# Conv A with its weights and casts prepared in pairs, and the sample KV caches loaded into the rotating weight slots

## The chip, the cores and the metric

The kernel runs as one program on 8 cores of one Trainium2 chip. Each core has its own slice of the batch and runs the same instructions; the cores don't talk to each other. The metric is device microseconds of the slowest core. Before the change the median of two runs is 5410.89 us (5409.32 to 5412.47).

## The reference, cut to what matters

One inference step of a two-layer decoder trunk, for a prompt (2048 tokens per core) and for samples (16 sequences of 4 tokens per core), with the same weights. Two parts of a layer are touched.

```
# mixer A: causal depthwise convolution of width 31, then a LayerNorm over channels
a, new_a = causal_dwconv(a_val * jax.nn.sigmoid(a_gate), buf_a, conv_a_w, conv_a_b)
y_a = jax.nn.silu(layernorm(a, ln_a_g, ln_a_b)) @ w_a_out
# memory cross-attention, 4 heads, 256 memory tokens; samples have a cached K and V of their own
q = (rmsnorm(x, g_xattn) @ w_q).reshape(n, t, X_HEADS, X_HEAD_DIM)
s = jnp.einsum('nthd,nmhd->nhtm', q, mem_k)
p = jax.nn.softmax(s * (X_HEAD_DIM ** -0.5), axis=-1)
o = jnp.einsum('nhtm,nmhd->nthd', p, mem_v).reshape(n, t, D_MODEL)
x = x + o @ w_xo
```

For the prompt the memory's K and V are computed once in a prologue; for each sample and layer they are read from `cache_mem_k` and `cache_mem_v` (one sample's K and V of a layer are 1 MB each as f32 in memory, 512 KB each as bf16 on the core).

## The kernel before, in words

A core works on five tiles of tokens one after the other, each through both layers. Tiles 0 to 2 hold 512 prompt tokens. Tiles 3 and 4 hold 256 prompt tokens and 8 samples of 4 tokens (N = 288). So conv A runs in ten stages (six of prompt tiles, four of sample tiles), and the sample attention in four.

Inside a layer the stages come in the order norm, A (gated linear unit and conv), B, C, D (with history buffers for the samples: st_a, st_b, st_d, loaded by SP's queue), merge of the four mixers with gates, w_mix_out, attention (w_q, scores, w_xo), FFN (w_up, conv, w_down). Weights are streamed anew in every layer of every tile. `load_w` (L303 to L308) takes the next of `NSLOT` = 5 buffers `WS`, in rotation, and issues the transfer on POOL's queue; the transfer casts f32 to bf16. A load waits until PE has read what lay in that slot five takes earlier. The class `Prog` keeps one list of instructions per engine; each engine runs its list in order, and the waits are worked out from the names of what an instruction reads and writes. So an instruction that waits holds up everything behind it on its engine.

Conv A (L535 to L557) works on four groups of 128 channels. For each group ACT casts the padded input to bf16 (L537, into block S0), POOL builds 31 diagonal 128x128 matrices in a weight slot (L543), PE multiplies them with 31 shifted views of the input and accumulates in one PSUM bank (through the helper `mm`, L299; in a sample tile 31 for the prompt segment and 31 for the samples), and ACT evicts the sum with its bias (L556, into S2). All four steps of a group are written before those of the next. Then `ln_stats` reads the four results of S2 on ACT.

In the attention of a sample tile the two halves of w_q are loaded and multiplied (L730 to L735), then the prompt segment is done with K and V of the prologue, then the samples one by one (L760 to L782). For sample si POOL issues the loads of K and V (L766, L767) into block S3 or S4, in turn; PE computes 16 small score matmuls, ACT the exponentials (L774), PE 16 small matmuls with V. The loads of sample si into a block wait until PE is done with sample si-2. Behind the last of these loads POOL's queue has the loads of w_xo, then those of w_up. The blocks S3 and S4 serve the mixers before and the FFN afterwards.

Of the kernel before, what the change touches and what calls it, by code (L numbers as in the profile page):

```python
# [8 lines left out]
AF = mybir.ActivationFunctionType  # L9
# [178 lines left out]
def build_program(tile_sel=None, nlayers=NL):  # L188
# [52 lines left out]
    with st:  # L241
# [238 lines left out]
        def layer(tc, l):  # L480
# [54 lines left out]
            for c in range(4):  # L535
                ub = SBb[0][:, c * 2 * BLK: c * 2 * BLK + ELA]
                P.op("act", lambda e, c=c, ub=ub: e.copy(ub, SB_[1][:, c * BLK: c * BLK + ELA]),  # L537
                     reads=[sq_(1, c)], writes=[sq_(0, c)])
                sl_ = cnt["slot"] % NSLOT
                cnt["slot"] += 1  # L540
                dw = WS[sl_][:, 0:31 * 128].rearrange("p (k j) -> p k j", k=31)
                wofs = l * PPL + PPO["conv_a_w"] + c * 31
                P.op("pool", lambda e, dw=dw, wofs=wofs: e.tensor_tensor(out=dw, in0=IDENT[:, :].unsqueeze(1).broadcast_to([128, 31, 128]),  # L543
                                                                         in1=PPt[:, wofs:wofs + 31].unsqueeze(2).broadcast_to([128, 31, 128]),
                                                                         op=ALU.mult),
                     reads=["ident", "pp"], writes=[f"ws{sl_}"])
                pb = next_ps()
                for sg in segs:
                    LA = 30 + sg.T
                    ubs = ub[:, sg.ebase(30):sg.ebase(30) + sg.S * LA]  # L550
                    if sg.S == 1:
                        ubv = lambda k, ubs=ubs, sg=sg: ubs[:, k:k + sg.T]
                    else:
                        ubv = lambda k, ubs=ubs, sg=sg: ubs.rearrange("p (s j) -> p s j", s=sg.S)[:, :, k:k + sg.T]
                    mm(fseg(sg, PS[pb][:, 0:N]), [(dw[:, k, :], ubv(k)) for k in range(31)], reads=[f"ws{sl_}", sq_(0, c)], psreg=f"ps{pb}")
                P.op("act", lambda e, pb=pb, c=c: e.activation(flat(tc, 2, c), PS[pb][:, 0:N], AF.Identity, bias=ppc(l, "conv_a_b", c)),  # L556
                     reads=[f"ps{pb}", "pp"], writes=[sq_(2, c)])  # L557
# [178 lines left out]
            for sg in segs:  # L736
# [20 lines left out]
                else:  # L757
                    ETS = STAT[1].bitcast(BF16)[:, 0:8 * n].rearrange("p (a x) -> p a x", a=8)
                    psc = next_ps()
                    pso = next_ps()  # L760
                    for si in range(sg.S):
                        s = sg.s0 + si
                        blk = 3 + (si % 2)
                        kv = SBb[blk][:, 0:2048].rearrange("p (j m) -> p j m", j=8)
                        vv = SBb[blk][:, 2048:4096].rearrange("p (c f) -> p c f", c=2)
                        P.dma("pool", lambda e, s=s, kv=kv: e.dma_start(out=kv, in_=ckT[l, s]), key=f"kv_S{blk}", writes=sblk(blk))  # L766
                        P.dma("pool", lambda e, s=s, vv=vv: e.dma_start(out=vv, in_=cvN[l, s]), key=f"kv_S{blk}", writes=sblk(blk))  # L767
                        for h in range(4):
                            for mc in range(2):
                                col = (h * 2 + mc) * n + si * TS  # L770
                                mm(PS[psc][:, col:col + TS],
                                   [(kv[:, 2 * h + dc, mc * 128:(mc + 1) * 128], bf8(0, 2 * h + dc, N)[:, c0 + si * TS:c0 + (si + 1) * TS]) for dc in range(2)],
                                   reads=sblk(blk) + [bf8r(0, 2 * h)], psreg=f"ps{psc}")
# [3 lines left out]
                        for j in range(8):  # L777
# [4 lines left out]
                               reads=sblk(blk) + ["stat1"], psreg=f"ps{pso}")  # L782
# [216 lines left out]
```

How the kernel before makes its waits and increments, by code:

```python
                def body(eng):  # L122
                    for i, o in enumerate(self.ops[engname]):
                        for t in o["waits"]:
                            s, v = resolve(t)
                            eng.wait_ge(s, v)
                        if o["kind"] == "w":
                            continue
                        inst = o["fn"](eng)
                        if o["kind"] == "d":
                            inst.then_inc(dsems[o["key"]], 16)
                        elif o["signal"]:
                            s, v = resolve(("e", engname, i))
                            inst.then_inc(s, 1)
```

## Time and profile before

| | |
|---|---|
| median of the runs | 5410.89 us |
| the profiled execution | 5431.27 us |
| its span on the slowest core (core 5) | 5429.6 us |
| spans of the eight cores | 5356.0 to 5429.6 us |
| PE busy (matmuls) | 3361.3 us, 62% |
| DVE, ACT, POOL busy | 2020.7, 1741.6, 843.0 us |
| queue of the POOL loads | 487.89 MB, 74.8% of the time of 16 DMA engines |
| mean granted TensorE clock | 0.807 to 0.816 of full speed |

The profile shows one execution, on the core that took longest; a time in it is counted from the first instruction. "Busy" leaves out the time in which an engine waits or only issues a transfer. An arrow `<-` names what ended the idle time before an instruction.

### The profile page before, as it was taken

What the parts mean: (1) busy time and instruction counts of PE and PEld (TensorE: products, weight loads), DVE (VectorE), ACT (ScalarE), POOL (GpSimd) and SP (SyncE); (2) the same over time, 40 slices, a digit from 0 to 9 for tenths busy, and PEclk for the clock granted to TensorE, in tenths of its full rate; (3) what the DMA queues carried; (4) which work ended last, traced back from release to release, by engine and by line L of the source; (5) the groups of instructions that cost most, each with busy time, mean ns of one, the idle gap of its engine ahead of it and who ended that gap; (6) DMA issues with size and microseconds to landing.
All of it is one profiled execution on the core that took longest, in us unless ns stands there. A gap on an engine that the chain in (4) does not pass through costs nothing.

```text
span 5429.6 us, 56893 instructions; the slowest of 8 cores (5356.0 to 5429.6 us)
## 1 busy us (share of the span) xinstructions
PE 3361.3 (62%) x17752; PEld 1728.4 (32%) x17752; DVE 2020.7 (37%) x3635; ACT 1741.6 (32%) x4160; POOL 843.0 (16%) x682
## 2 busy tenths in 40 slices
PE   3787777767687775777777743555264345453445
PEld 1333333323233332333332332333143233332333
DVE  2335334614462363337243612252234312341225
ACT  1314332623263243325231621152114221241125
POOL 2101301120121112011200120022012200130011
PEclk7888889888898998888888875777577667677768
DMA  8677757856695876688657979898979699999999
GB/s 147 86 100 87 79 81 108 96 95 92 94 105 78 116 84 86 84 117 94 74 80 95 100 79 63 126 142 80 59 111 152 81 64 112 131 98 68 95 133 107
DMA packets 890471, 526.02 MB, mean 97 GB/s; under 512 B 389312, under 2 KB 853824, under 8 KB 889792
## 3 DMA queue, kind: packets, MB, share of 16 engines
q0 software_dynamic: 723088, 487.89, 74.8%
q1 hardware_dynamic: 167088, 34.49, 6.8%
q8 instruction: 149, 2.44, 0.2%
q14 instruction: 146, 1.20, 0.1%
HBM read 991.74 MB, written 18.44 MB: 186 GB/s over the span
## 4 chain that ended last, share of the span: by engine, by line
PE 37%; DMA 20%; ACT 16%; DVE 13%; issue 7%; SPq 5%; ACTq 1%; DVEq 0%; POOL 0%; POOLq 0%
PE PS L299 37%; DMA WS<-w_in 9%; DVE S L841 4%; SPq L461 3%; ACT S L835 3%; ACT S L825 3%; DMA S<-st_b 2%; DVE HB L428 2%; ACT SQ L417 2%; DMA S<-cvN 2%; DVE GS L749 2%; DMA WS<-w_xo 2%; ACT S L834 1%; DVE S L662 1%; DMA WS<-w_mv 1%
## 5 line engine op out<-in xcount | busy, mean ns | idle before, releaser
L299 PE MATMUL PS<-HB,WS 128*128 128x512 bf16 (+1 forms) x9280 | 1933.7, 368 | 757.8 <-DMA WS<-w_in 213.1
L299 PEld LDWEIGHTS PS<-HB,WS 128*128 128x128 bf16 x9280 | 959.7, 105 | 1691.1 <-issue 939.4
L299 PE MATMUL PS<-S,WS 128*128 128x512 bf16 (+3 forms) x4264 | 738.8, 336 | 399.0 <-DVE S L850 180.8
L841 DVE SCALAR_TENSOR_TENSOR S<-S,PP 128x256 f32<-128x256 f32 (+1 forms) x1232 | 654.7, 532 | 202.7 <-ACT S L835 110.6
L299 PEld LDWEIGHTS PS<-S,WS 128*128 128x128 bf16 x4264 | 397.6, 102 | 740.0 <-issue 456.9
L307 POOL DMA_DIRECT2D WS<-w_in x160 | 141.1, 882 | 1974.1 <-PE PS L299 1969.0
L697 ACT ACTIVATE GS<-PS 128x512 f32<-128x512 f32 (+1 forms) x320 | 167.4, 524 | 730.6 <-PE PS L299 715.8
L299 PE MATMUL PS<-SQ,ONES 128*128 128x512 bf16 (+1 forms) x440 | 153.6, 524 | 376.0 <-ACT SQ L417 259.9
L417 ACT ACTIVATE SQ<-XT 128x4096 bf16<-128x4096 f32 (+1 forms) x35 | 105.7, 3021 | 865.6 <-DVE XT L721 755.9
L813 POOL DMA_DIRECT2D WS<-w_up x220 | 192.5, 886 | 959.3 <-PE PS L299 905.9
L721 DVE TENSOR_TENSOR XT<-XT,PS 128x512 f32<-128x512 f32 (+1 forms) x240 | 142.7, 595 | 509.3 <-PE PS L299 509.3
L825 ACT ACTIVATE S<-PS,PP 128x512 f32<-128x512 f32 (+1 forms) x440 | 305.8, 695 | 80.5 <-PE PS L299 80.0
L543 POOL TENSOR_TENSOR WS<-IDENT,PP 128x3968 bf16<-128x3968 f32 x40 | 272.3, 6823 | 305.9 <-PE PS L299 305.9
L703 DVE TENSOR_TENSOR GS<-PS,GS 128x512 f32<-128x512 f32 (+1 forms) x240 | 143.6, 598 | 444.8 <-ACT GS L697 265.7
L299 PE MATMUL PS<-YIN,WS 128*128 128x512 bf16 (+1 forms) x1280 | 304.3, 364 | 2.3 <-DVE S L700 2.3
L835 ACT COPY S<-PS 128x256 f32<-128x256 f32 (+1 forms) x616 | 254.1, 412 | 55.1 <-ACT S L834 2.4
L428 DVE SCALAR_TENSOR_TENSOR HB<-XT,PP,STAT 128x512 bf16<-128x512 f32 (+1 forms) x240 | 143.3, 670 | 319.7 <-ACT STAT L421 319.7
L447 DVE TENSOR_TENSOR STAT<-PS,STAT 128x512 f32<-128x512 f32 (+1 forms) x20 | 12.0, 598 | 556.9 <-PE PS L299 556.9
L307 POOL DMA_DIRECT2D WS<-w_down x80 | 107.4, 1342 | 610.6 <-PE PS L299 610.6
L299 PEld LDWEIGHTS PS<-SQ,ONES 128*128 128x128 bf16 x440 | 53.8, 131 | 459.9 <-issue 449.5
L299 PEld LDWEIGHTS PS<-YIN,WS 128*128 128x128 bf16 x1280 | 133.7, 105 | 122.8 <-issue 19.3
L749 DVE RECIPROCAL GS<-PS 128x512 f32<-128x512 f32 (+1 forms) x40 | 108.4, 2711 | 164.2 <-PE PS L299 164.2
(123 smaller groups left out, 2529.1 us busy)
## 6 DMA issues: line engine op xcount, KB each, us to landing
WS<-w_in POOLq DMA_DIRECT2D x160, 1024.0 KB, 16.5
WS<-w_up POOLq DMA_DIRECT2D x220, 512.0 KB, 11.8
WS<-w_down POOLq DMA_DIRECT2D x80, 704.0 KB, 10.2
WS<-w_mix_out POOLq DMA_DIRECT2D x20, 1024.0 KB, 22.8
WS<-w_q POOLq DMA_DIRECT2D x20, 1024.0 KB, 12.1
WS<-w_xo POOLq DMA_DIRECT2D x20, 1024.0 KB, 18.9
S<-ckT POOLq DMA_DIRECT2D x32, 512.0 KB, 8.1
S<-cvN POOLq DMA_DIRECT2D x32, 512.0 KB, 11.1
```

The costliest lines, as they stand in the source:

```text
L299: ins = e.matmul(ps_ap, l, r, start=(i == 0), stop=(i == n - 1))
L307: P.dma("pool", lambda e: e.dma_start(out=view, in_=src_ap), key=f"w{s}", writes=[f"ws{s}"])
L417: P.op("act", lambda e: e.activation(SQ[:, :, 0:N], XT[:, :, 0:N], AF.Square), reads=R("x", 8), writes=["sq"])
L428: P.op("dve", lambda e, c=c, g=g: e.scalar_tensor_tensor(out=HB[:, c, 0:N], in0=XT[:, c, 0:N], scalar=g, in1=STAT[0][:, 0:N], op0=ALU.mult ...
L461: P.dma("sp", lambda e, c=c, sg=sg: e.dma_start(out=ext(sg, blk, c, H, 0, H), in_=st_d_ap[l, :, c, sg.s0:sg.s0 + sg.S, :]), key=f"in_S{blk ...
L543: P.op("pool", lambda e, dw=dw, wofs=wofs: e.tensor_tensor(out=dw, in0=IDENT[:, :].unsqueeze(1).broadcast_to([128, 31, 128]), in1=PPt[:, w ...
L697: P.op("act", lambda e, pg=pg, g=g: e.activation(GS[g][:, 0:N], PS[pg][:, 0:N], AF.Sigmoid), reads=[f"ps{pg}"], writes=[f"gs{g}"])
L749: P.op("dve", lambda e, pd=pd, g=g, n=n: e.reciprocal(GS[g][:, 0:n], PS[pd][:, 0:n]), reads=[f"ps{pd}"], writes=[f"gs{g}"])
L813: P.dma("pool", lambda e, wv=wv, src=src, a_=a_: e.dma_start(out=wv[:, :, a_, :], in_=src[:, :, a_, :]), key=f"w{s}", writes=[f"ws{s}"])
L825: P.op("act", lambda e, r=r, pb=pb, j=j: e.activation(flat(tc, 1, r), PS[pb][:, 0:N], AF.Identity, bias=ppc(l, "ffn_conv_b", j), scale=ppc ...
L835: P.op("act", lambda e, r=r, pb=pb, sg=sg, T=T: e.copy(ext(sg, 0, r, 2, 2, 2 + T), fseg(sg, PS[pb][:, 0:N])), reads=[f"ps{pb}"], writes=[s ...
L841: P.op("dve", lambda e, r=r, wk=wk, k=k, sg=sg, T=T: e.scalar_tensor_tensor(out=fseg(sg, flat(tc, 1, r)), in0=ext(sg, 0, r, 2, k, k + T), ...
```

## The change

In conv A the loop over four groups becomes a loop over two pairs: for both groups of a pair the cast and the build are written first, then the matmuls of both, then both evictions. In the sample attention the caches no longer go to S3 and S4 but take weight slots out of the rotation, one slot per sample with K in its first half and V in its second; the loads of two samples are written ahead of the loop, and those of sample si+2 at the head of pass si.

```diff
@@ -532,29 +532,38 @@
                          reads=[f"ps{pb}", sq_(0, c)], writes=[sq_(1, c)])
             hist_out(tc, l, 1, 30, HA, "ha", o_ap, o_as)
             ELA = tc.extlen(30)
-            for c in range(4):
-                ub = SBb[0][:, c * 2 * BLK: c * 2 * BLK + ELA]
-                P.op("act", lambda e, c=c, ub=ub: e.copy(ub, SB_[1][:, c * BLK: c * BLK + ELA]),
-                     reads=[sq_(1, c)], writes=[sq_(0, c)])
-                sl_ = cnt["slot"] % NSLOT
-                cnt["slot"] += 1
-                dw = WS[sl_][:, 0:31 * 128].rearrange("p (k j) -> p k j", k=31)
-                wofs = l * PPL + PPO["conv_a_w"] + c * 31
-                P.op("pool", lambda e, dw=dw, wofs=wofs: e.tensor_tensor(out=dw, in0=IDENT[:, :].unsqueeze(1).broadcast_to([128, 31, 128]),
-                                                                         in1=PPt[:, wofs:wofs + 31].unsqueeze(2).broadcast_to([128, 31, 128]),
-                                                                         op=ALU.mult),
-                     reads=["ident", "pp"], writes=[f"ws{sl_}"])
-                pb = next_ps()
-                for sg in segs:
-                    LA = 30 + sg.T
-                    ubs = ub[:, sg.ebase(30):sg.ebase(30) + sg.S * LA]
-                    if sg.S == 1:
-                        ubv = lambda k, ubs=ubs, sg=sg: ubs[:, k:k + sg.T]
-                    else:
-                        ubv = lambda k, ubs=ubs, sg=sg: ubs.rearrange("p (s j) -> p s j", s=sg.S)[:, :, k:k + sg.T]
-                    mm(fseg(sg, PS[pb][:, 0:N]), [(dw[:, k, :], ubv(k)) for k in range(31)], reads=[f"ws{sl_}", sq_(0, c)], psreg=f"ps{pb}")
-                P.op("act", lambda e, pb=pb, c=c: e.activation(flat(tc, 2, c), PS[pb][:, 0:N], AF.Identity, bias=ppc(l, "conv_a_b", c)),
-                     reads=[f"ps{pb}", "pp"], writes=[sq_(2, c)])
+            for cb_ in (0, 2):
+                prep = {}
+                for c in (cb_, cb_ + 1):
+                    ub = SBb[0][:, c * 2 * BLK: c * 2 * BLK + ELA]
+                    P.op("act", lambda e, c=c, ub=ub: e.copy(ub, SB_[1][:, c * BLK: c * BLK + ELA]),
+                         reads=[sq_(1, c)], writes=[sq_(0, c)])
+                    sl_ = cnt["slot"] % NSLOT
+                    cnt["slot"] += 1
+                    dw = WS[sl_][:, 0:31 * 128].rearrange("p (k j) -> p k j", k=31)
+                    wofs = l * PPL + PPO["conv_a_w"] + c * 31
+                    P.op("pool", lambda e, dw=dw, wofs=wofs: e.tensor_tensor(out=dw, in0=IDENT[:, :].unsqueeze(1).broadcast_to([128, 31, 128]),
+                                                                             in1=PPt[:, wofs:wofs + 31].unsqueeze(2).broadcast_to([128, 31, 128]),
+                                                                             op=ALU.mult),
+                         reads=["ident", "pp"], writes=[f"ws{sl_}"])
+                    prep[c] = (ub, dw, sl_)
+                pbs = {}
+                for c in (cb_, cb_ + 1):
+                    ub, dw, sl_ = prep[c]
+                    pb = next_ps()
+                    pbs[c] = pb
+                    for sg in segs:
+                        LA = 30 + sg.T
+                        ubs = ub[:, sg.ebase(30):sg.ebase(30) + sg.S * LA]
+                        if sg.S == 1:
+                            ubv = lambda k, ubs=ubs, sg=sg: ubs[:, k:k + sg.T]
+                        else:
+                            ubv = lambda k, ubs=ubs, sg=sg: ubs.rearrange("p (s j) -> p s j", s=sg.S)[:, :, k:k + sg.T]
+                        mm(fseg(sg, PS[pb][:, 0:N]), [(dw[:, k, :], ubv(k)) for k in range(31)], reads=[f"ws{sl_}", sq_(0, c)], psreg=f"ps{pb}")
+                for c in (cb_, cb_ + 1):
+                    pb = pbs[c]
+                    P.op("act", lambda e, pb=pb, c=c: e.activation(flat(tc, 2, c), PS[pb][:, 0:N], AF.Identity, bias=ppc(l, "conv_a_b", c)),
+                         reads=[f"ps{pb}", "pp"], writes=[sq_(2, c)])
             pm = ln_stats(tc, 2)
             ln_apply(2, pm)
             for c in range(4):
@@ -758,19 +767,31 @@
                     ETS = STAT[1].bitcast(BF16)[:, 0:8 * n].rearrange("p (a x) -> p a x", a=8)
                     psc = next_ps()
                     pso = next_ps()
+                    kvs = {}
+
+                    def issue_kv(si, sg=sg):
+                        if si >= sg.S or si in kvs:
+                            return
+                        s_ = sg.s0 + si
+                        sl_ = cnt["slot"] % NSLOT
+                        cnt["slot"] += 1
+                        kv_ = WS[sl_][:, 0:2048].rearrange("p (j m) -> p j m", j=8)
+                        vv_ = WS[sl_][:, 2048:4096].rearrange("p (c f) -> p c f", c=2)
+                        P.dma("pool", lambda e, s_=s_, kv_=kv_: e.dma_start(out=kv_, in_=ckT[l, s_]), key=f"w{sl_}", writes=[f"ws{sl_}"])
+                        P.dma("pool", lambda e, s_=s_, vv_=vv_: e.dma_start(out=vv_, in_=cvN[l, s_]), key=f"w{sl_}", writes=[f"ws{sl_}"])
+                        kvs[si] = (kv_, vv_, f"ws{sl_}")
+
+                    issue_kv(0)
+                    issue_kv(1)
                     for si in range(sg.S):
-                        s = sg.s0 + si
-                        blk = 3 + (si % 2)
-                        kv = SBb[blk][:, 0:2048].rearrange("p (j m) -> p j m", j=8)
-                        vv = SBb[blk][:, 2048:4096].rearrange("p (c f) -> p c f", c=2)
-                        P.dma("pool", lambda e, s=s, kv=kv: e.dma_start(out=kv, in_=ckT[l, s]), key=f"kv_S{blk}", writes=sblk(blk))
-                        P.dma("pool", lambda e, s=s, vv=vv: e.dma_start(out=vv, in_=cvN[l, s]), key=f"kv_S{blk}", writes=sblk(blk))
+                        issue_kv(si + 2)
+                        kv, vv, kvr = kvs[si]
                         for h in range(4):
                             for mc in range(2):
                                 col = (h * 2 + mc) * n + si * TS
                                 mm(PS[psc][:, col:col + TS],
                                    [(kv[:, 2 * h + dc, mc * 128:(mc + 1) * 128], bf8(0, 2 * h + dc, N)[:, c0 + si * TS:c0 + (si + 1) * TS]) for dc in range(2)],
-                                   reads=sblk(blk) + [bf8r(0, 2 * h)], psreg=f"ps{psc}")
+                                   reads=[kvr, bf8r(0, 2 * h)], psreg=f"ps{psc}")
                         P.op("act", lambda e, si=si, n=n, ETS=ETS, psc=psc: e.activation(ETS[:, :, si * TS:(si + 1) * TS],
                                                                                  PS[psc][:, 0:8 * n].rearrange("p (a x) -> p a x", a=8)[:, :, si * TS:(si + 1) * TS], AF.Exp),
                              reads=[f"ps{psc}"], writes=["stat1"])
@@ -779,7 +800,7 @@
                             col = j * n + si * TS
                             mm(PS[pso][:, col:col + TS],
                                [(vv[:, mc, j * 128:(j + 1) * 128], ETS[:, 2 * h + mc, si * TS:(si + 1) * TS]) for mc in range(2)],
-                               reads=sblk(blk) + ["stat1"], psreg=f"ps{pso}")
+                               reads=[kvr, "stat1"], psreg=f"ps{pso}")
                     pd = next_ps()
                     for h in range(4):
                         mm(PS[pd][:, h * n:(h + 1) * n], [(ONES[:, 2, :], ETS[:, 2 * h + mc, :]) for mc in range(2)],
```

## Rows read from the trace of the kernel before

**Rows 1.** The chain that ended last: shares of the span by engine.

```profile
PE 37%; DMA 20%; ACT 16%; DVE 13%; issue 7%; SPq 5%; ACTq 1%; DVEq 0%; POOL 0%; POOLq 0%
```

**Rows 2.** Timeline, tile 1 layer 0, conv A: start, us, engine, line, operation.

```profile
662.78 0.69 ACT L556 ACTIVATE S<-PS,PP 128x512 f32<-128x512 f32 x1 [7.11 <-PE PS L299]
...
663.37 0.64 ACT L537 CAST S<-S 128x542 bf16<-128x542 f32 x1
...
664.15 6.87 PE L299 MATMUL PS<-S,WS 128*128 128x512 bf16 x31 [1.46 <-ACT S L537]
```

**Rows 3.** Timeline of the same stage in tile 3 layer 0, PE.

```profile
3215.46 4.33 PE L299 MATMUL PS<-S,WS 128*128 128x256 bf16 x62 [1.29 <-ACT S L537]
```

**Rows 4.** Totals of waits, whole span, core 5: us, times, longest us.

```profile
POOL WS L307 <- PE PS L299: 3009.9, 251, 61.0
...
DVE S L575 <- DMA S<-st_b: 251.0, 4, 72.0
...
PE PS L299 <- DMA S<-cvN: 139.0, 24, 9.9
...
PE PS L299 <- ACT S L537: 96.4, 40, 23.2
```

**Rows 5.** Stretches, core 5: us, engines' busy us (count), PEclk, DMA share, GB/s written.

```profile
3209.00:3297.00 88.00, 29.98 (x290) 23.25 (x290) 3.48 (x9) 14.29 (x32) 5.84 (x7) 0.72 1.01 89
```

**Rows 6.** Stretches of the four sample attentions, core 5, columns as in Rows 5.

```profile
3463.00:3487.00 24.00, 14.22 (x97) 10.26 (x98) 7.56 (x17) 5.09 (x6) 2.14 (x4) 0.79 1.09 175
...
3487.00:3505.00 18.00, 12.57 (x145) 9.10 (x143) 9.80 (x12) 5.84 (x16) 1.07 (x2) 0.95 0.01 2
...
3505.00:3548.00 43.00, 5.66 (x160) 5.10 (x160) 0.36 (x1) 0.99 (x5) 12.36 (x18) 0.50 0.98 150
...
4046.00:4067.00 21.00, 15.92 (x156) 11.62 (x154) 10.24 (x12) 6.25 (x17) 1.07 (x3) 0.74 0.02 2
...
4627.00:4645.00 18.00, 12.63 (x148) 9.35 (x146) 9.74 (x12) 5.94 (x17) 1.05 (x2) 0.95 0.03 5
...
5188.00:5207.00 19.00, 14.12 (x146) 10.26 (x145) 9.62 (x11) 6.25 (x17) 0.63 (x2) 0.86 0.02 5
```

**Rows 7.** Stretches, core 5: a prompt tile (C, D), a sample FFN.

```profile
735.00:800.00 65.00, 42.99 (x177) 20.13 (x178) 28.15 (x59) 23.57 (x43) 2.88 (x4) 0.76 0.26 40
...
3576.00:3640.00 64.00, 42.66 (x264) 27.06 (x264) 41.85 (x112) 50.00 (x191) 13.17 (x14) 0.87 1.33 161
```

**Rows 8.** Timeline of PE, tile 3 layer 0: w_mix_out, w_q, samples, w_xo.

```profile
3463.55 8.00 PE L299 MATMUL PS<-MB,WS 128*128 128x288 bf16 x64 [1.89 <-DVE MB L709]
...
3481.92 10.08 PE L299 MATMUL PS<-HB,WS 128*128 128x288 bf16 x64 [6.11 <-DVE HB L428]
...
3501.72 0.54 PE L299 MATMUL PS<-S 128*128 128x4 bf16 x16 [0.21 <-DVE GS L749]
...
3503.25 0.57 PE L299 MATMUL PS<-S 128*128 128x4 bf16 x16
...
3548.76 0.57 PE L299 MATMUL PS<-S 128*128 128x4 bf16 x16 [5.22 <-DMA S<-cvN]
...
3556.09 6.62 PE L299 MATMUL PS<-S,WS 128*128 128x288 bf16 x32 [5.46 <-DMA WS<-w_xo]
...
3563.15 4.08 PE L299 MATMUL PS<-S,WS 128*128 128x288 bf16 x32 [0.45 <-DMA WS<-w_xo]
```

**Rows 9.** Timeline of POOL's queue, tile 3 layer 0: issues of transfers.

```profile
3503.93 0.53 POOL L766 DMA_DIRECT2D S<-ckT  x1 [38.79 <-PE PS L299]
...
3516.92 0.53 POOL L766 DMA_DIRECT2D S<-ckT  x1 [10.44 <-PE PS L299]
...
3537.70 1.81 POOL L307 DMA_DIRECT2D WS<-w_xo  x2
```

**Rows 10.** Stretches of a sample attention on core 2, columns as in Rows 5.

```profile
5141.00:5149.00 8.00, 1.14 (x32) 1.02 (x32) 0.00 (x0) 0.20 (x1) 0.67 (x2) 0.50 1.03 205
...
5155.00:5174.00 19.00, 3.41 (x96) 3.07 (x96) 0.00 (x0) 0.59 (x3) 9.14 (x12) 0.50 1.01 168
```

## The prediction

> **What bounds the kernel now.** I read the chain that ended last first. It has no single owner: PE holds 37% of the span, waits for DMA 20%, ACT 16% [rows 1]. So a change is worth what the wait it touches ends with in its own stage, and I went to the two stages by the timeline, the totals of waits, and the table of stretches. In the prompt tiles (N = 512) the reader is to see, in the stage conv A, PE standing still between two channel groups for two ACT instructions: 662.78 to 664.15, an eviction and then a cast [rows 2]. In the sample tiles the same hole is 1.29 us [rows 3], but behind it lies a wait for st_b [rows 4] under a DMA that is full [rows 5]. In the four sample attentions the reader is to see PE waiting for cvN, 24 times, 139.0 us together [rows 4], after a stretch of about 18 us in which the DMA engines move nothing [rows 6].
>
> **Part 1, conv A in pairs.** Nothing is added or removed: 40 casts, 40 builds of the diagonal weights on POOL, 40 matmul chains of 31 (or 62), 40 evictions stay. POOL's order stays (build 0, 1, 2, 3, then the w_in loads), and so does each slot's predecessor in the rotation of five; PE's order stays. Only ACT's order changes, from cast 0, evict 0, cast 1, evict 1, ... to cast 0, cast 1, evict 0, evict 1, cast 2, cast 3, evict 2, evict 3. Before, cast c+1 stood behind evict c, which waits for the matmuls of c; so PE paid evict (0.69) + cast (0.64) + hand-overs = 1.46 us of idling at each of three borders [rows 2]. Afterwards the casts 1 and 3 run under the matmuls of 0 and 2 (6.87 us [rows 2]) and two of three borders vanish; the border 1 to 2 keeps its price, because evict 1 still stands ahead of cast 2. Nothing comes later: cast 1 is through while evict 0 still waits for its matmuls, and the layer-norm statistics follow evict 3 as before. If the cover (the matmuls) were gone, the casts would cost 0.64 each again.
>
> Prompt tiles: 3 tiles x 2 layers = 6 stages, 6 x 2 x 1.46 = 17.5 us. Does it pass on? The loads on POOL's queue wait for PE to free a slot, 3009.9 us in all [rows 4], so an earlier PE makes an earlier load; and ahead of the tile's next waits for w_in the DMA share is 0.26 [rows 7]. I take all 17.5; the low end is 0 should the next load absorb it.
>
> Sample tiles: 4 stages x 2 x 1.29 = 10.3 us at most [rows 3]. What is late next is st_b: DVE waits for it 251.0 us in four stages [rows 4], its transfers and the weight loads share the engines, and from 3209 to 3297 the DMA share is 1.01 [rows 5]. That full stretch begins when the matmuls of group 0 free the first slot, a moment that the pairing doesn't move. So nearly all of it is swallowed: 0 to 10.3, I take a quarter, 2.6 us.
>
> **Part 2, the KV caches in the weight slots.** Same 32 + 32 transfers, same bytes, same POOL issue time (0.53 + 0.55 us a sample, in a queue that mostly waits). Removed: the two buffers in S3 and S4, through which kv(i) had to wait until PE was done with sample i-2. Added: kv(i) takes a slot out of five, so it waits for what used that slot five takes ago. Counting back: kv0 waits for the last gate unit, kv1 and kv2 for the two w_mix_out units (PE done with both by 3471.6), kv3 and kv4 for the two w_q units (done at about 3487 and 3492), kv5, kv6, kv7 for samples 0, 1, 2 [rows 8]. Before, kv2 was issued at 3503.93, kv4 at 3516.92, and w_xo behind kv7 at 3537.70 [rows 9].
>
> What that does to the DMA: q0, q1, kv0 and kv1 keep it busy until 3487; then it stands empty until 3505 (share 0.01, 2 GB/s); then it is full (0.98, 150 GB/s) and PE's every sample waits for it [rows 6]. Six samples are 6.3 MB written in 43 us, 7.2 us each, against about 1.6 us of PE and ACT work for a sample [rows 6, 8]. So from 3505 to the w_xo loads the stage is paced by transfers. With the slots, kv2 is queued before 3487, kv3 at 3487 and kv4 at 3492: 18 us at 150 GB/s take 2.7 MB of the 3.1 MB of kv2 to kv4; they end near 3508, while kv5 is issued at about 3504. The queue doesn't run dry again, and its end moves forward by the empty stretch. Over the four stages these are 18, 21, 18 and 19 us at shares of 0.01 to 0.03 [rows 6]: 76, of which I count 75.
>
> Upper bound: three samples leave the paced part, 3 x 7.2 = 21.5 us a stage, 86 in all. Lower bound: 0, if the memory gives no more in the filled stretch.
>
> Behind it in POOL's queue stand w_xo and w_up. Their slots were free before and now wait for samples 3, 4 and 5 to 7. As kv7 itself waits for sample 2 instead of 5, they are issued earlier in time: w_xo after sample 3, about 3508 instead of 3537.70; the first w_up after sample 5, about 3517, against a first use in the FFN (3576 before [rows 7]) some 26 us behind the last sample. Before, w_xo landed right behind the last sample's cache and was waited for by 5.46 us [rows 8]; I take the same again, so everything from there on moves with it. In the FFN PE, DVE and ACT are at 67%, 65% and 78% of the stretch and DMA at 1.33 with 161 GB/s [rows 7]; its loads are paced by slots that PE frees, so it moves as a block. S3 and S4 being free earlier serves nobody: the FFN writes them long after.
>
> One rule weighs on the lower bound. The rows show two rates for the same transfers: core 2 gets 205 GB/s in the first 8 us of a sample stage and 168 later, core 5 150 [rows 6, 10]; each byte written is two bytes read. The Trainium skill, HBM Reference, section Specifications (TRN2), says that two cores share a memory domain of about 716 GB/s, some 358 each when both stream, and that a core alone gets more. By that page no more than 179 GB/s written could fill the stretch with a busy partner, 5.9 us a sample (an estimate from the page), and the sum would stay at 95; but what fills one core's empty stretch may be taken from its partner, which is a rival below.
>
> **Sum.** 75 + 17.5 + 2.6 = 95 us. The profiled execution took 5431.27 us (span of the slowest core 5429.6); 5431 - 95 = 5336. It lies 20 us above the median of the two runs, 5410.89; the terms are the same size in both, so the time is 5411 - 95 = **5316 us**, 1.8% less. By bounds: all at the low end 5411; all at the high end 86 + 17.5 + 10.3 = 114, so 5297.
>
> **Rivals.**
> *More than the sum.* The filled stretch runs at 205 instead of 150 GB/s [rows 10], so kv2 to kv4 are all there by 3505, and the sample tiles' conv passes on: 5297, at the most some 5285 if deep queues lift the rate in the rest as well. For it: the stretch 3463 to 3487, with more transfers queued, had 175 GB/s [rows 6]. Against: that stretch has other packets in it, and the rate within one stage falls with time, not with depth [rows 10]. Chance 0.17.
> *The partner pays.* If the fall from 205 to 150 GB/s [rows 6, 10] is the stream of another core, 18 us filled here slow one elsewhere by as much: 18 x (1 - 150/205) = 4.8 us a stage, 19 in all, 5335, when the other's stream is on its path; were the memory the bound throughout, the whole 75 would go and 5391 be left (conv alone). Against the full loss: shares of 0.26 and 0.01 on the path [rows 6, 7] mean that the cores aren't bound by it throughout. 0.14 for 5355 to 5411.
> *Slower.* The place is the same queue: five samples in flight make the transfers themselves slow. After 3487, 8.4 MB (kv2 to kv7, w_xo) follow; before, they were done at about 3563 with the last w_xo. They end later than that from 8.4 MB / 76 us = 110 GB/s downwards; at 75 GB/s, half of today's, it is 112 us, 36 too many, 4 x 36 = 144, less 20 for conv: 5535. Against: with w_up's six transfers queued the rate is 161 [rows 7]. 0.06 for slower by over 2%, together with anything unforeseen.
> *The pairing does nothing* because the border wait moves into the statistics: 5334, inside the forecast's own range.
>
> **How the numbers follow.** The forecast has 0.63, with a range of its own of 5300 to 5340. Low 5288 takes in the first rival, high 5355 the partner's milder form; left out are 0.14 and 0.06. About 2% (108 us) is what a measurement of this kernel can tell from no change; faster by over 2% is below 5303: 0.20 (the first rival, and a little of the forecast's edge). Slower by over 2%: 0.06. The rest, 0.74, is within 2%.
>
> **What would show it.** Right, part 1: PE waits for the casts 20 times instead of 40 [rows 4], with borders 0 to 1 and 2 to 3 closed and 1 to 2 still at about 1.46. Right, part 2: a DMA share near 1 between the w_q matmuls and the first sample; the first four or five samples 1.6 us apart, then three at about 7; waits for cvN near 70 us instead of 139; w_xo issued some 30 us earlier. Sample conv: closed holes, but the wait for st_b longer by as much. Wrong: a rate in the sample stage well under 150 GB/s, PE waiting for w_up, or a st_b wait that doesn't grow. The forecast falls if the FFN after the sample stage takes longer than before.

## The result and the profile after

| | before | after |
|---|---|---|
| median of all runs, measured side by side | 5451.47 us (23 runs) | 5378.04 us (24 runs) |
| median of the runs that the ratio compares | 5430.65 us (14) | 5359.43 us (14) |
| ratio | | 0.9873 [0.9842, 0.9904] |
| the profiled execution | 5431.27 us | 5376.82 us |
| mean span of its eight cores | 5391.1 us | 5313.8 us |

In some runs of every kernel one die (cores 0 to 3 or 4 to 7) shows a lower clock and the time is longer; they stand in the medians of all runs and are left out of the ratios and of every mean below, while a mean "by dies" takes each die without the lower clock by itself. The change makes the kernel faster by 1.3%, inside what counts as no change. 5378 us is 62 us above the forecast of 5316 and above the range's upper end, 5355.

The chain that ended last, after, has the same shape as before [rows 1], with a little less waiting for DMA and SP's queue (SPq):

```profile
PE 41%; DMA 19%; ACT 15%; DVE 14%; issue 7%; SPq 3%; ACTq 1%; DVEq 0%; another core or an unknown queue 0%; POOL 0%; POOLq 0%
```

**Conv A.** Timeline of PE in tile 1 layer 0, after (it answers to [rows 2]):

```profile
642.64 13.57 PE L299 MATMUL PS<-S,WS 128*128 128x512 bf16 x62 [1.92 <-ACT S L539]
657.68 13.57 PE L299 MATMUL PS<-S,WS 128*128 128x512 bf16 x62 [1.46 <-ACT S L539]
```

Two groups now run as one block of 62 matmuls with no hole in it, and the border between the pairs is 1.46 us, to the digit the border of before.

**The totals of waits** after, core 5 (us, times, longest; they answer to [rows 4]):

```profile
POOL WS L307 <- PE PS L299: 3000.8, 252, 49.9
...
DVE S L584 <- DMA S<-st_b: 215.0, 4, 60.0
...
PE PS L299 <- ACT S L539: 121.5, 20, 40.2
...
PE PS L299 <- DMA WS<-cvN: 63.3, 15, 5.1
```

PE waits for the casts 20 times instead of 40. The total rose all the same, 96.4 to 121.5: the first wait of a stage holds all that the stage is late for, up to 40.2 us. So a total over unlike waits says less than the count.

**The sample attention.** Three stretches of tile 3 layer 0 after, core 5: up to the end of the first w_q half, from there to the first sample, and the samples (columns as in [rows 6]):

```profile
3452.00:3476.00 24.00, 14.77 (x105) 10.60 (x102) 7.16 (x16) 5.54 (x8) 2.13 (x4) 0.79 1.11 155
3476.00:3491.40 15.40, 11.83 (x87) 8.08 (x84) 8.68 (x10) 4.96 (x13) 2.13 (x4) 0.74 1.03 158
3491.40:3522.00 30.60, 7.51 (x224) 6.89 (x224) 1.47 (x3) 1.56 (x8) 8.44 (x12) 0.50 1.04 155
```

The stretch that stood at a DMA share of 0.01 [rows 6] is full, at 158 GB/s. POOL's queue in that stage, after (it answers to [rows 9]):

```profile
3476.34 0.53 POOL L780 DMA_DIRECT2D WS<-ckT  x1 [15.33 <-PE PS L299]
...
3480.26 0.53 POOL L780 DMA_DIRECT2D WS<-ckT  x1 [2.85 <-PE PS L299]
...
3492.96 0.53 POOL L780 DMA_DIRECT2D WS<-ckT  x1 [11.64 <-PE PS L299]
...
3497.44 0.89 POOL L307 DMA_DIRECT2D WS<-w_xo  x1 [0.45 <-issue]
```

These are kv3, kv4, kv5 and the first w_xo. PE in the same stage after, from the first sample to w_xo (it answers to [rows 8]; the rows with 16 matmuls are the scores of the samples 0, 3, 4 and 7):

```profile
3490.69 0.61 PE L299 MATMUL PS<-S,WS 128*128 128x4 bf16 x16
...
3495.25 0.57 PE L299 MATMUL PS<-S,WS 128*128 128x4 bf16 x16
...
3501.77 0.56 PE L299 MATMUL PS<-S,WS 128*128 128x4 bf16 x16 [4.89 <-DMA WS<-cvN]
...
3521.11 0.56 PE L299 MATMUL PS<-S,WS 128*128 128x4 bf16 x16 [5.13 <-DMA WS<-cvN]
...
3529.28 10.56 PE L299 MATMUL PS<-S,WS 128*128 128x288 bf16 x64 [6.31 <-DMA WS<-w_xo]
```

The samples 0 to 3 follow each other at 1.5 us, and from sample 4 on each waits for its cache. From the first sample's start to the last one's the stage takes 30.4 us; before it was 47.0 (3501.72 to 3548.76 in [rows 8]).

**Stage by stage.** From the timelines of all eight cores of the two profiled executions I cut each layer at fixed instructions (the square of the norm, the first cast, the last eviction, and so on). Difference after minus before, us, mean over the cores, summed over the ten stages or the stages named:

| stage | difference | spread over the cores (standard deviation) |
|---|---|---|
| conv A, six prompt stages | -17.6 | |
| conv A, four sample stages | -10.3 | 9 (all ten) |
| samples, four stages | -68.3 (-16.7, -16.5, -17.4, -17.7) | 10 |
| norm, B, D, merge | +6.6, +2.0, +6.9, +0.5 | 37, 25, 32, 25 |
| FFN and w_down | +0.7 | 3, 12 |

Both mechanisms are there at nearly the sizes forecast. What lies between this table and the time of the slowest core is the matter of the experiments.

### The profile page after: what moved, and what is told of

Read it like the earlier page. It is cut to its first block, busy times and chain, and to the rows that moved or that the text cites. A ratio compares the mean times of both kernels' runs of the same rounds, so it can differ in the third digit from the quotient of the medians.

```text
span 5375.3 us, 56872 instructions; the slowest of 8 cores (5275.8 to 5375.3 us)
## 1 busy us (share of the span) xinstructions
PE 3389.8 (63%) x17752; PEld 1741.3 (32%) x17752; DVE 2018.1 (38%) x3635; ACT 1737.2 (32%) x4160; POOL 842.5 (16%) x682
## 3 DMA queue, kind: packets, MB, share of 16 engines
q1 hardware_dynamic: 167088, 34.49, 6.7%
## 4 chain that ended last, share of the span: by engine, by line
PE 41%; DMA 19%; ACT 15%; DVE 14%; issue 7%; SPq 3%; ACTq 1%; DVEq 0%; another core or an unknown queue 0%; POOL 0%; POOLq 0%
PE PS L299 40%; DMA WS<-w_in 9%; DVE S L862 4%; DMA S<-st_b 3%; SPq L461 3%; ACT S L856 2%; DVE HB L428 2%; ACT S L846 2%; DMA WS<-w_xo 2%; ACT SQ L417 2%; DVE GS L758 2%; DVE S L671 1%; DMA WS<-w_mv 1%; ACT S L855 1%; DMA WS<-w_down 1%
## 5 line engine op out<-in xcount | busy, mean ns | idle before, releaser
L299 PE MATMUL PS<-S,WS 128*128 128x512 bf16 (+4 forms) x4776 | 774.3, 324 | 505.0 <-DVE S L871 179.3
L299 PEld LDWEIGHTS PS<-S,WS 128*128 128x128 bf16 x4776 | 423.4, 104 | 855.9 <-issue 560.8
## 6 DMA issues: line engine op xcount, KB each, us to landing
WS<-ckT POOLq DMA_DIRECT2D x32, 512.0 KB, 16.7
```

The costliest lines, as they stand in the source:

```text
L299: ins = e.matmul(ps_ap, l, r, start=(i == 0), stop=(i == n - 1))
```

## The experiments

Three sets of kernels, each set on one chip with its own runs of the kernel before. I give the ratio (slowest core) and the mean span over the eight cores, since the slowest core stands 29 to 82 us above that mean, by the kernel, and it isn't always the same core. "Give or take" is one standard error; several of these means are of two to five runs, so it is rough. The mean of before was 5361.5 us in the first set, 5331.5 in the second, 5377.4 in the third.

### Each part alone, and the change again

The kernel before with the hunk of conv A alone:

```diff
-            for c in range(4):
+            for cb_ in (0, 2):
+                prep = {}
+                for c in (cb_, cb_ + 1):
...
```

> The kernel before with the conv pairing alone. Theory (the pairing's gain passes on in prompt tiles and is swallowed by the wait for st_b in sample tiles): two of three holes per stage close, conv A shorter by 2.9 us in each of the six prompt stages and by 2.6 in each of the four sample stages; the time falls by about 18 us (ratio 0.9967), since the 10 us of the sample tiles come back as a longer wait for st_b. Rival (everything passes on): 28 us, ratio 0.9948. Rival (nothing passes on): ratio 1.000.

Measured: ratio 0.9955 [0.9920, 0.9989]; mean over the cores 5340.9, 21 us less, give or take 7 (by dies 20, give or take 5). So the pairing is worth something at the end, but the number can't tell 18 (nothing passes on in the sample tiles) from 28 (everything does).

The kernel before with the hunk of the sample attention alone:

```diff
-                        kv = SBb[blk][:, 0:2048].rearrange("p (j m) -> p j m", j=8)
+                        kv_ = WS[sl_][:, 0:2048].rearrange("p (j m) -> p j m", j=8)
```

> The kernel before with the caches in the weight slots alone. Theory (an empty stretch of the DMA is filled and the stage moves forward as a block): the stretch from sample 0 to sample 7 shorter by 17 us in each of the four stages on the mean of the cores, the time down by 68 us (ratio 0.9874). Rival (what one core fills, another core pays): the same 17 us in the stage, but the waits for the small history transfers (st_a, st_b, st_d) and for w_in grow by some 5 us a stage on the mean of the cores, the time down by 50 us or less (ratio 0.991 or above).

Measured: ratio 0.9947 [0.9913, 0.9981]; mean over the cores 5295.6, 66 us less, give or take 4; the samples are 69.1 us shorter in the stage table. So the filled stretches are a gain for the sum of the cores: they aren't taken from the partners, or by no more than the error.

The changed kernel itself, on the chip of the second set:

> The changed kernel once more, beside the kernel before on this chip, to compare the mean of the eight cores with the slowest core. Theory (the terms of the sum hold for every core, and the slowest core is the one that drew the longest waits in the sample tiles' small transfers): the mean over the cores falls by 85 to 95 us, the slowest core's time by 50 to 95, since it stands 40 to 70 us above the mean in both kernels. Rival (the filled stretch makes cores wait more elsewhere): the mean falls by 60 us or less.

Measured: ratio 0.9858 [0.9804, 0.9912]; mean over the cores 5243.9, 87.6 us less, give or take 6; slowest core (mean of the runs) 5295.6 against 5369.5, 74 less. The two parts, though measured on another chip, add up: 21 + 66 = 87.

### Are the samples paced by bytes?

The changed kernel without V's transfers; the matmuls with V read K's bytes.

```diff
-                        vv_ = WS[sl_][:, 2048:4096].rearrange("p (c f) -> p c f", c=2)
+                        vv_ = WS[sl_][:, 0:2048].rearrange("p (c f) -> p c f", c=2)
...
-                        P.dma("pool", lambda e, s_=s_, vv_=vv_: e.dma_start(out=vv_, in_=cvN[l, s_]), key=f"w{sl_}", writes=[f"ws{sl_}"])
```

> The changed kernel without the transfers of V in the sample attention (the matmuls read K's bytes in their place, so the samples' attention isn't that of the reference): half the bytes per sample. Theory (after the fill the stage is paced by bytes): the last three samples come about 3 us apart instead of 6, the stretch from sample 0 to 7 falls from 27 us to 11 to 15, w_xo comes earlier, and the time falls by another 45 to 65 us. Rival (paced by the time from issue to landing of a transfer): they stay near 6 apart and the stretch over 22 us.

Mean spacing of the samples, us, over eight cores and four stages, from the starts of their exponentials:

| | 0-1 | 1-2 | 2-3 | 3-4 | 4-5 | 5-6 | 6-7 |
|---|---|---|---|---|---|---|---|
| before | 1.67 | 10.14 | 5.99 | 6.67 | 6.16 | 6.52 | 6.73 |
| changed | 1.60 | 1.58 | 1.96 | 3.07 | 6.04 | 6.27 | 6.28 |
| without V | 1.59 | 1.56 | 1.51 | 1.49 | 2.46 | 3.50 | 3.13 |

Half the bytes, half the spacing of the last three; the stage falls by another 11.6 us, and the mean over the cores by 44 (two runs, 5197.4 and 5202.3), which is 4 x 11.6 = 46. A gain in this stage passes on to the end. The run leaves out half the transfers together with half the bytes; that the bytes set the pace rests on the stretches above, with DMA shares of 1.03 and 1.04. What is left of the waits for the caches in that kernel (view of the waits):

```profile
PE PS L299 <- DMA WS<-ckT: 19.2, 11, 2.8
```

### The third border

The changed kernel with all four casts and builds ahead of the matmuls.

```diff
-            for cb_ in (0, 2):
+            for cb_ in (0,):
                 prep = {}
-                for c in (cb_, cb_ + 1):
+                for c in range(4):
```

> The changed kernel with all four casts and builds of conv A ahead of the first matmuls. Theory (a border costs evict plus cast as long as the cast stands behind the evict on ACT): PE waits for a cast 10 times instead of 20, the border from group 1 to 2 closes as well, 1.46 us in six prompt stages and 1.3 in four sample stages, so conv A is shorter by another 14 us and the time by 9 to 14. Rival (the border 1 to 2 has another cause, the build on POOL of the fourth group or a bank of PSUM): the hole stays or moves to the border 2 to 3.

Measured: ratio 0.9833 [0.9805, 0.9862]; mean over the cores 5261.9, 100 less, give or take 5. That is 12 more than the changed kernel gained, uncertain by 7 and from another chip. Conv A of a prompt stage is 4.9 us shorter than before instead of 3.2, so the cast behind the evict was the cause of the third border, and not the build on POOL or a bank of PSUM. The waits, where 20 have become 10:

```profile
PE PS L299 <- ACT S L539: 94.0, 10, 38.2
```

### Is the conv of the sample tiles on the path?

Four idle ACT copies ahead of each pair's casts, in the sample stages only.

```diff
             for cb_ in (0, 2):
+                if any(sg.kind == "s" for sg in segs):
+                    for _ in range(4):
+                        P.op("act", lambda e: e.copy(SQ[:, 0:4, :], SQ[:, 0:4, :]), reads=["sq"], writes=["sq"])
```

> The changed kernel with eight idle copies of about 1.9 us on ACT in conv A of each sample stage, four ahead of each pair of casts: 15 us a stage on ACT and PE, 60 us in all, and nothing in the prompt tiles. Theory (in sample tiles conv A is hidden behind small transfers that crawl through a full DMA): conv A grows by 15 us a stage, B shrinks by 10 to 15, and the mean of the cores rises by under 20 us against the changed kernel. Rival (conv A is on the path): it rises by 60 us.

Measured: ratio 0.9919 [0.9874, 0.9963]. Four of the eight copies stand ahead of the first cast, so the stage is to be counted from the last gate (DVE's product ahead of the casts), not from the first cast as in the table above. On core 0, tile 3 layer 0, ACT's first copy and the first pair of casts:

```profile
3124.99 1.89 ACT L538 COPY SQ<-SQ 128x2048 bf16<-128x2048 bf16 x1
...
3133.02 1.21 ACT L542 CAST S<-S 128x558 bf16<-128x558 f32 x2
```

From the last gate to the last eviction the four stages take 161.1 us instead of 92.8 in the changed kernel, 68 more (mean over the cores). B behind them is 79 us shorter, 257.2 instead of 336.5. The mean over the cores rose by 23, give or take 9 (by 9, give or take 5, by dies). So between an eighth and a third of what is done to this stage comes out at the end: most of it is hidden. It is a blunt probe: the delay stands ahead of the first matmuls, so it also moves the moment from which the slots come free, which the pairing does not.

### What stands behind the conv of the sample tiles

My theory was the wait for st_b. The changed kernel with st_b's loads issued right behind st_a's:

```diff
             hist_in(tc, l, 1, 30, HA, "ha", st_a)
+            hist_in(tc, l, 4, 2, HBh, "hb_", st_b)
...
-            hist_in(tc, l, 4, 2, HBh, "hb_", st_b)
             wv, wr = win_unit(4)
```

> The changed kernel, with the loads of st_b issued right behind those of st_a, ahead of conv A, instead of behind it. Theory (in a sample tile the end of B is set by the landing of st_b under a full DMA, so conv A isn't on the path there): DVE's wait for st_b, 215 us in four stages in the changed kernel, falls under 40; B ends 30 to 50 us earlier in each sample stage; part of it comes back as a wait for st_d; ratio to the kernel before about 0.96 to 0.97. Rival (B is bound by the weight loads of the same stretch, st_b only happens to land with them): the wait moves from st_b to w_in, and the ratio stays at 0.985 to 0.99.

Measured: ratio 0.9895 [0.9872, 0.9919], mean over the cores 76 us less: no better than the changed kernel. In the stage table B is 200 us shorter than before, but C is 120 longer, D 35, merge 27. The wait has moved, and not to w_in as the rival had it (view of the waits, core 7):

```profile
ACT L599 <- DMA o_as<-S: 158.8, 3, 67.9
```

Where DVE waited for st_b, ACT now waits in the next mixer until st_a's new history (o_as) has drained out of the block that it wants to write. So it isn't one transfer. The small ones of SP's queue (st_a, st_b, st_d in, o_as out) take long beside the weights. In the kernel before, one of 8 KB for st_b takes 38.8 us from issue to landing (table of DMA issues: count, KB each, median us):

```profile
S<-st_b SPq DMA_DIRECT2D x16, 8.0 KB, 38.8
```

When one of them is out of the way, the next is waited for.

The test of that: all casts first, and the small transfers taken out of the stage. st_b and st_d are loaded whole in the prologue and written whole at the end, st_a comes as one transfer ahead of the layer, o_as leaves as one transfer from a contiguous buffer; small ACT copies move the pieces.

```diff
+        P.dma("sp", lambda e: e.dma_start(out=STB[:], in_=st_b.rearrange("l p c s j -> p l c s j")), key="in_STB", writes=["stb0", "stb1"])
...
-                        P.dma("sp", lambda e, c=c, sg=sg: e.dma_start(out=ext(sg, blk, c, H, 0, H),
-                                                                       in_=st_d_ap[l, :, c, sg.s0:sg.s0 + sg.S, :]),
-                              key=f"in_S{blk}", writes=[sq_(blk, c)])
+                        P.op("act", lambda e, c=c, sg=sg, src=src: e.copy(ext(sg, blk, c, H, 0, H), src),
+                             reads=[rg], writes=[sq_(blk, c)])
```

> The changed kernel with all four casts first, and with the samples' histories held on the core: st_b and st_d are loaded whole in the prologue and written back whole at the end, st_a comes in one transfer ahead of the layer and o_as leaves in one, each through a contiguous buffer and ACT copies, so that the small transfers (rows of 8 to 120 bytes) are gone. Theory (they, not the weight loads, set the sample tiles' time from the norm to the merge): B falls from 84 us a sample stage to 40 or 50, D from 44 to 25, norm by a few us; the time falls by 200 us or more, ratio to the kernel before 0.94 to 0.95. Rival (weight loads bind): the waits move to w_in and the ratio stays above 0.97.

Measured: ratio 0.9255 [0.9207, 0.9302], mean over the cores 4903, 428 less. B is 222 us shorter than before (52 to 59 in each sample stage), D 117, norm 33, more than expected in B and D. No wait for st_a, st_b, st_d or o_as is left among the larger ones. The hardware queue in the page's table of DMA queues (packets, MB, share of 16 engines), first of the changed kernel, then of this one:

```profile
q1 hardware_dynamic: 167088, 34.49, 6.7%
```

```profile
q1 hardware_dynamic: 72592, 34.48, 2.8%
```

The same bytes in less than half the packets: that gave back 4 points of the engines' time. The whole fell by 428 us, give or take 15, of which the third border and the change account for 100 (the kernel with all casts ahead, on another chip); the staging itself is worth some 330, or 6%. The Trainium skill, DMA: Bandwidth & Descriptors, section Rules for kernel authors, says that many small transfers are to be made into one large one, as small ones pay mostly overhead; these two kernels agree. The price that they show is in the waits: 4 points of the engines' time are little beside 222 + 117 us in B and D, where other engines wait for the last of the small transfers. The staging changes two things at once, though: the rows are longer, and most of the transfers are no longer issued in the stage that needs them. No run parts the two.

On another chip, once more:

> The staged kernel (histories held on the core, caches in the weight slots, all four casts first) once more, as the base for the three beside it. Both theories: ratio to the kernel before 0.92 to 0.93, the mean of the cores 420 to 430 us below it.

Measured: ratio 0.9094 [0.8991, 0.9197], mean over the cores 4905, 472 us less. That is more than expected, but the kernel before has only two runs in this mean; the 4903 of the first chip agrees. This version beats both kernels.

### The two parts, in a kernel without that wait

In the staged kernel the scatter of B and D is gone, so the parts can be weighed again. Each is compared with the staged kernel on the same chip, by the means over the cores and, as there are few runs, by dies. The delay (eight idle ACT copies ahead of the casts, in the sample stages):

```diff
+                    for _ in range(8):
+                        P.op("act", lambda e: e.copy(SQ[:, 0:4, :], SQ[:, 0:4, :]), reads=["sq"], writes=["sq"])
```

> The staged kernel with eight idle copies on ACT ahead of conv A in each sample stage, 15 us a stage, 60 us in all. Theory (without the small transfers conv A of a sample tile is on the path): the mean of the cores rises by 50 to 60 us against the staged kernel. Rival (the weight loads behind conv A hide it anyway): by under 25 us, as in the changed kernel.

PE's conv block in tile 3 layer 0, first the staged kernel, then with the delay:

```profile
3180.67 18.54 PE L304 MATMUL PS<-S,WS 128*128 128x256 bf16 x248 [3.69 <-ACT S L565]
```

```profile
3180.07 19.41 PE L304 MATMUL PS<-S,WS 128*128 128x256 bf16 x248 [19.38 <-ACT S L568]
```

The delay is 15.7 us a stage here, 63 in all by the stage table, and none of the stages behind it gets any of it back; the mean over the cores rose by 51, give or take 14 (4956.3; ratio 0.918 [0.904, 0.932]), by dies 60, give or take 7. Now the stage is on the path.

Conv A as in the kernel before, everything else staged:

```diff
-            for cb_ in (0,):
-                prep = {}
+            for c in range(4):
...
```

> The staged kernel with conv A as it was before (cast, build, matmuls, evict, group by group): three holes a stage come back, 6 x 3 x 1.46 = 26 us in the prompt tiles and 4 x 3 x 1.29 = 15 in the sample tiles. Theory (now both pass on): the mean of the cores rises by 35 to 45 us. Rival (the sample tiles' part stays hidden): by 26 or less.

```profile
3209.44 4.33 PE L304 MATMUL PS<-S,WS 128*128 128x256 bf16 x62 [3.69 <-ACT S L563]
3215.06 4.34 PE L304 MATMUL PS<-S,WS 128*128 128x256 bf16 x62 [1.29 <-ACT S L563]
3220.68 4.33 PE L304 MATMUL PS<-S,WS 128*128 128x256 bf16 x62 [1.29 <-ACT S L563]
3226.30 4.34 PE L304 MATMUL PS<-S,WS 128*128 128x256 bf16 x62 [1.29 <-ACT S L563]
```

The three holes of 1.29 are back (PE, tile 3 layer 0). Conv A is longer by 4.9 in each prompt stage and by 3.0 to 4.3 in each sample stage, 44 together; the mean over the cores rose by 38, give or take 13 (4943.5; ratio 0.9165 [0.909, 0.924]), by dies 40, give or take 9. That fits all of the 44; that the prompt tiles' 29 alone came out isn't excluded.

The caches in S3 and S4 as before, everything else staged:

```diff
-                        kv_ = WS[sl_][:, 0:2048].rearrange("p (j m) -> p j m", j=8)
+                        kv = SBb[blk][:, 0:2048].rearrange("p (j m) -> p j m", j=8)
```

> The staged kernel with the caches in S3 and S4 as before the change. Theory (the empty stretch of the DMA is worth the same wherever the rest of the tile is bound): the stretch from sample 0 to 7 grows by 17 us a stage and the mean of the cores by 65 to 75 us. Rival (in a faster kernel with more traffic per us the fill is paid for elsewhere): by 50 us or less.

The stage table has the samples longer by 17.7, 18.1, 18.3 and 18.4, 72.6 together; the mean over the cores is 4957.7, 53 more, from one run, so that number is the least certain; by dies it is 61, give or take 7. It lies between the theory (65 to 75) and the rival (50 or less) and doesn't decide between them. The old wait is back:

```profile
PE PS L304 <- DMA S<-cvN: 139.4, 24, 9.5
```

## Why the prediction was wrong by its time, and right by its mechanisms

**What held.** *Conv A, prompt tiles.* Two of three borders closed, the third stayed at 1.46. 17.5 us forecast, 17.6 in the stage table; that these two agree so closely is luck. On six cores the six stages lost 19.5 us, because a joined block also takes less than two single ones (13.57 against 2 x 6.87). On cores 6 and 7 they lost 12.4: their first stage ran at a granted clock of 0.78, where core 0 had 1.00, and took 7.1 us longer. That the gain passes on rested on the low DMA share ahead of the next loads [rows 7]; the pairing alone gave 21 us, give or take 7, on the mean core against 17.5 + 2.6 = 20.1 forecast, so something passes on, and whether all of it isn't settled.

*The counting back of the slots.* The first sample starts 11.0 us earlier than before (3490.69 against 3501.72), so 11.0 is to be added to the times after. kv3, kv4, kv5 and w_xo were forecast at 3487, 3492, 3504 and 3508; they came at 3487.3, 3491.3, 3504.0 and 3508.4. The waits for cvN came to 63.3, forecast near 70.

*The rest moves as a block.* w_xo was waited for by 6.31 us (5.46 before), and FFN and w_down changed by 0.7 us in ten stages.

**The rivals.** "More than the sum" needed 205 GB/s in the filled stretch; it had 158. "The partner pays" falls with the KV part alone, where the mean over all cores lost 66 us. The Trainium skill, HBM Reference, section Specifications (TRN2), gives each of two busy cores about 358 GB/s, which the prediction made into 179 written as an estimate; 155 to 158 in the three stretches agrees in so far as it lies below; the 205 of [rows 10] lies above, and no run shows whether that core's partner was busy then. "Slower" needed less than 110 GB/s. "The pairing does nothing" falls with the pairing alone.

**What failed.** Two terms were mis-sized: the level from which the sum was taken off (5411), and the sum itself (95). On the mean core the change took 87.6, on the slowest core 71 (5430.65 - 5359.43; the interval of the ratio allows 52 to 86) and 74 on another chip. The time missed by 62 us, of which

- about 20 is the step "the time is 5411 - 95". It set the level by the median of two runs. The 14 runs of before that the ratio compares have 5430.65, which is the profiled execution's time (5431.27), not that of the two runs: they lay at the quick end of it. The working had 5336 in its hand and put it aside.
- about 24 is the sum on the slowest core, 71 instead of 95. Of it 7 is the term of the KV stretches, 75, which measured 68.3 in the stage table. The step that fell short is "its end moves forward by the empty stretch". The length of the stretch was right, although it was read from core 5 alone: in the traces of all eight cores before, the time around the start of the samples with the DMA engines under 15% busy is 75.2 us in four stages on the mean core. Of these 75 the stage gave back 68.3, between 56.7 and 86.1 by the core (on core 5 74.9, so that core's agreement is chance). Where the rest goes isn't shown; one sign is that kv4 was forecast to be there by 3508 and came some 5 us later in those terms, with kv5 to kv7 in flight beside it.
- about 19 lies between the two medians of the result's table (5378.04 and 5359.43), a difference that the two runs shown gave no sign of.

The remaining part of the 24, some 17, stays open. The norm, B, D and merge of the sample tiles spread by 25 to 37 us from core to core between two executions, more than all of it; a slowest core is the one that this scatter hit, and the gain on it need not be the gain on the mean. On core 5 conv A gained only 5.6 of the 28, since two of its sample stages took 36 us where the other cores took 22 (no row names the cause), and the norm cost 30.5 more and B 36.1 less. Whether the slowest core truly gains less or the two numbers only scatter can't be told: 74 and 88 in the second set are uncertain by 15 and 6. With the KV part alone the slowest core gained 40, give or take 14, and the mean core 66, give or take 4; that leans to the first, without proving it.

**The sample conv, 2.6 of 10.3.** The holes closed locally in full, -10.3. What came of it at the end is below what the changed kernel's scatter lets one read; the delay puts it between an eighth and a third, and the quarter that the sum took lies in there. As the quarter was a choice and the probe is blunt, that confirms only that most is swallowed. The reason given for it was too narrow. It named st_b, and the sign "the wait for st_b longer by as much" didn't show: on core 5 the total went from 251.0 to 215.0, with st_a's going the other way (83.9 to 111.7). With st_b out of the way, o_as took its place. What limits these stages is the group of small transfers beside the weights; in the staged kernel, without them, a delay of the same stage counts nearly in full (60 of 63).

The range failed for that reason as well. It was built from the bounds of the terms, and it held no allowance for the level of the kernel itself, which over the three sets lay at 5361.5, 5331.5 and 5377.4 on the mean core.

## What to carry to other kernels

Look for a stretch with idle DMA engines ahead of a stage that is paced by transfers: prefetching into it was worth nine tenths of the idle stretch here (68 of 75 us), and the count-back through the slot rotation gave the issue times to half a microsecond. A local gain counts only where nothing behind it is late anyway: put an idle delay into the stage, measure how long it made the stage from a point ahead of the delay, and see how much comes out; and when a wait is taken away, look for what waits next before counting it. Forecast a time from the level of many runs and of all cores, and leave room in the range for that level.

## What the runs showed of the hardware

Small rows beside a stream of weights cost far more than their bytes. With 94,496 packets fewer in the hardware queue (167,088 - 72,592) and the same 34.5 MB, B and D of the four sample stages are 222 + 117 us shorter. The new history of A leaves in the same stage in both kernels, as four transfers from short rows before and as one from a contiguous buffer in the staged kernel, and the one of four times the size lands sooner:

```profile
o_as<-S SPq DMA_DIRECT2D x16, 120.0 KB, 22.4
```

```profile
o_as<-MB SPq DMA_DIRECT2D x4, 480.0 KB, 5.0
```

More transfers in flight hardly changed the rate (150 GB/s before, 155 after while the samples run), but shared it out. With five slots a cache took longer to land, by the median from issue to landing in the tables of DMA issues, first before, then after, while the stage got shorter:

```profile
S<-cvN POOLq DMA_DIRECT2D x32, 512.0 KB, 11.1
```

```profile
WS<-cvN POOLq DMA_DIRECT2D x32, 512.0 KB, 19.3
```

So a transfer that is needed first seems to be delayed by those queued behind it: sample 4 waited 4.89 us although its load had been issued 21 us earlier. No run tried that by itself.
